# A decoder layer's token norms: the squares of the residual tiles summed over tiles by TensorE instead of GpSimd

**Profile.** The page is one execution under the profiler, slowest core; times in us unless marked ns, Lnnn a source line. Parts: engine busy times, 40 slices in busy tenths (PEclk is TensorE's granted clock), DMA queues, the critical chain, the costliest instruction groups (busy, mean ns, idle before and its releaser), DMA issues.

```text
span 2863.8 us, 51854 instructions
## 1 busy us (share of the span) xinstructions
PE 2747.4 (96%) x21777; PEld 2545.1 (89%) x21777; DVE 1389.0 (49%) x1714; ACT 1049.8 (37%) x1066; POOL 105.5 (4%) x118
## 2 busy tenths in 40 slices
PE   6799999999999999999998999989999999999998
PEld 2499989999999888899986999878799999999998
DVE  0444445444445655556645555454544445444455
ACT  1333333333334423533322444333433333333343
POOL 0000000000002000000001000001000000000021
PEclk8799999999999999999999999999999999999999
DMA  9766665666665767423355566666666545555453
GB/s 375 276 250 233 252 222 181 225 250 231 227 231 176 266 258 299 142 104 114 108 200 185 203 230 232 238 242 234 243 237 252 180 151 178 203 179 177 162 169 137
DMA packets 93640, 604.97 MB, mean 211 GB/s; under 512 B 10560, under 2 KB 10688, under 8 KB 35152
## 3 DMA queue, kind: packets, MB, share of 16 engines
q1 hardware_dynamic: 88720, 582.06, 56.3%
q0 software_dynamic: 4368, 19.94, 1.9%
q10 hardware_dynamic: 432, 1.21, 0.1%
HBM read 590.55 MB, written 12.62 MB: 211 GB/s over the span
## 4 chain that ended last, share of the span: by engine, by line
PE 86%; DMA 6%; DVE 3%; ACT 3%; issue 2%; POOL 0%; DVEq 0%; ACTq 0%; SPq 0%
PE acc L1794 24%; PE acc L1795 23%; PE acc L1802 22%; PE mp L1867 4%; DMA out_delta_s<-tbuf 2%; DMA raw<-in_ada 2%; PE acc L2023 2%; PE acc L2022 2%; ACT whi L771 2%; PE acc L2028 2%; DMA raw<-in_win 1%; DVE wlo L1176 1%; PE mp L2096 1%; PE mp L2088 1%; PE mp L1877 1%
## 5 line engine op out<-in xcount | busy, mean ns | idle before, releaser
L1176 DVE TENSOR_TENSOR wlo<-raw,whi 128x2048 fp32r<-128x2048 f32 (+2 forms) x445 | 930.8, 2092 | 860.5 <-ACT whi L771 860.3
L1794 PE MATMUL acc<-xhi,whi 128*128 128x264 f32 x4064 | 1024.5, 289 | 15.9 <-ACT whi L771 15.9
L1795 PE MATMUL acc<-xlo,whi 128*128 128x264 f32 x4064 | 1009.7, 286 | 0.0
L771 ACT ACTIVATE whi<-raw 128x2048 fp32r<-128x2048 f32 (+2 forms) x445 | 777.5, 1747 | 558.8 <-PE acc L1802 404.5
L1794 PEld LDWEIGHTS acc<-xhi,whi 128*128 128x128 f32 x4064 | 770.9, 190 | 93.9 <-issue 84.5
L1795 PEld LDWEIGHTS acc<-xlo,whi 128*128 128x128 f32 x4064 | 772.2, 190 | 0.1
L1802 PE MATMUL acc<-xhi,wlo 128*128 128x264 f32 x4064 | 532.0, 284 | 0.0
L1802 PEld LDWEIGHTS acc<-xhi,wlo 128*128 128x128 f32 x4064 | 506.4, 188 | 0.1
L1794 PE MATMUL acc<-uhi,whi 128*128 128x264 f32 x1408 | 349.8, 285 | 6.0 <-DVE ulo L1310 6.0
L1795 PE MATMUL acc<-ulo,whi 128*128 128x264 f32 x1408 | 349.3, 285 | 0.0
L1794 PEld LDWEIGHTS acc<-uhi,whi 128*128 128x128 f32 x1408 | 265.8, 189 | 6.6 <-issue 6.6
(11 more groups left out here) (342 smaller groups left out, 1901.0 us busy)
## 6 DMA issues: line engine op xcount, KB each, us to landing
raw<-in_up SPq DMA_DIRECT2D x176, 1024.0 KB, 5.0
raw<-in_ada SPq DMA_DIRECT2D x144, 1024.0 KB, 6.5
raw<-in_down SPq DMA_DIRECT2D x128, 704.0 KB, 4.1
raw<-in_win SPq DMA_DIRECT2D x69, 1024.0 KB, 6.9
raw<-in_wgate SPq DMA_DIRECT2D x32, 1024.0 KB, 4.9
raw<-in_wout SPq DMA_DIRECT2D x16, 1024.0 KB, 5.6
raw<-in_wproj SPq DMA_DIRECT2D x24, 512.0 KB, 4.4
raw<-in_cache SPq DMA_DIRECT2D x12, 1024.0 KB, 6.0
```

The source lines that it names most:

```text
L771: act.activation(whi[:, s.slot(SPLIT), 0:width], raw[:, r.slot(RAW), 0:width], ACT.Copy)\
L1176: v.tensor_tensor(wlo[:, s.slot(SPLIT), 0:width], raw[:, r.slot(RAW), 0:width], whi[:, s.slot(SPLIT), 0:width].bitcast(F32), ALU.subtract)\
L1794: mm(dst, w, xh, start=starts and k == 0, stop=False)
L1795: mm(dst, w, xl, start=False, stop=False)
```

**Starting point.**

- median of three: 2865.16 us (2863.05 to 2865.72)
- profiled execution: 2865.72 us, span 2863.8 us
- PE busy: 2747.4 us, 96% of the span
- DVE, ACT, POOL busy: 1389.0, 1049.8, 105.5 us
- chain that ended last: PE 86%, DMA 6%, DVE 3%, ACT 3%
- L716 POOL adds into sacc: 32, 1936 ns each on average

**Reference program.**

```python
def rmsnorm(x, g):
    xf = x.astype(F32)
    xf = xf * lax.rsqrt(jnp.mean(xf * xf, axis=-1, keepdims=True) + NORM_EPS)
    return (xf * g.astype(F32)).astype(x.dtype)

def trunk(x, c, pos, states, p):
    ...
        h = h + 0.5 * gt1[:, None] * swiglu(modulate(h, p['norm_ffn1'][l], sh1, sc1),
                                            p['w_ffn1_up'][l], p['w_ffn1_down'][l])
    ...
        y, nh, ns, nkv = mixer(modulate(h, p['norm_mix'][l], shm, scm), pos, conv_hist, s0, kv_bufs, p, l)
        h = h + gtm[:, None] * y
        h = h + 0.5 * gt2[:, None] * swiglu(modulate(h, p['norm_ffn2'][l], sh2, sc2),
                                            p['w_ffn2_up'][l], p['w_ffn2_down'][l])
    ...
    return rmsnorm(h, p['norm_final']), new_states
```

**Modification.** The additions on GpSimd and their totals are taken out. TensorE instead multiplies each square with the matrix of ones as soon as the program order lets it, and accumulates over the 16 tiles in PSUM (mp bank 0): in the down projections the square of tile q-1 is summed between the two panels of tile q, in the output projection after the panel of the next tile. The square of the last tile is summed at the end of the stage, as before. ScalarE waits for the count of these matmuls instead of the count of additions before it writes a square buffer again. In the down stages the first of the four rounds of the loop is written out, since its first tile has no square to sum.

```diff
--- before.py
+++ after.py
@@ -182,6 +182,7 @@
 SLOT = 3 * G
 W_A, W_B = H * P, 2 * S * P
 SH1, SC1, GT1, SHM, SCM, GTM, SH2, SC2, GT2 = (KD * i for i in range(NMOD))
+N_SQ = 2 * KD
 T_FF1, T_OUT, T_FF2 = 0, 2 * KD, 3 * KD
 
 W_Z, W_BA, W_DWA = CT, CT + H, CT + H + 1
@@ -293,7 +294,6 @@
         ntemp = cursor[0]
         sq = place("sq", [2, NT], F32, ntemp)
         t1 = place("t1", [2, T])
-        sacc = place("sacc", [NT])
         out = place("out", [KD, NT], F32, body)
 
         h_at = xhi_at - 4 * KD * NT
@@ -400,7 +400,6 @@
         blo = place("blo", [S, NT], F32R, oB_at)
         mgd = place("mgd", [4, NT], F32, body + 4 * NT * (G + 6), oT_at)
         sqo = place("sqo", [2, NT], F32, body)
-        sacco = place("sacco", [NT])
 
         def gates(q, n=1):
             return gt_lo[:, q:q + n, :] if q < KD else gt_hi[:, q - KD:q - KD + n, :]
@@ -450,7 +449,6 @@
         h_tile = sem("h_tile")
         sample_gated = sem("sample_gated")
         square_ready = sem("square_ready")
-        square_added = sem("square_added")
         square_summed = sem("square_summed")
         root_ready = sem("root_ready")
         norm_ready = sem("norm_ready")
@@ -705,19 +703,6 @@
             nc.gpsimd.tensor_tensor(both[:, :, :], pick[:, 0, :, :], pick[:, 1, :, :], ALU.add)\
               .then_inc(picks_ready, 1)
 
-            def add_squares(n, buf, total):
-
-                done = (KD + 2) * n
-                nc.gpsimd.memset(buf[:, 1, :], 0.0).then_inc(square_added, 1)
-                nc.gpsimd.memset(total[:, :], 0.0).then_inc(square_added, 1)
-                for q in range(KD):
-                    pool.wait_ge(square_ready, KD * (n + 1) + q)
-                    pool.wait_ge(square_added, done + q + 2)
-                    nc.gpsimd.tensor_tensor(total[:, :], total[:, :], buf[:, (q + 1) % 2, :], ALU.add)\
-                      .then_inc(square_added, 1)
-
-            pool.wait_ge(square_summed, KD)
-            add_squares(0, sq, sacc)
             pool.wait_ge(x_lo, N_FIRST + KD + 1)
             pool.dma_start(spill, h[:, :, :]).then_inc(h_spilled, 16)
             pool.dma_start(stc[:, :, :, :], t["stc"]).then_inc(hist_loaded, 16)
@@ -753,9 +738,6 @@
                     .then_inc(v_stored, 16)
             pool.wait_ge(merged_ready, KD // 4)
             pool.dma_start(h[:, :, :], spill).then_inc(h_loaded, 16)
-            add_squares(1, sqo, sacco)
-            pool.wait_ge(square_summed, KD + 4)
-            add_squares(2, sq, sacc)
 
 
         @block.scalar
@@ -816,10 +798,10 @@
                     act.activation(xhi[:, k, 0:T], t1[:, k % 2, :], ACT.Identity,
                                    bias=mod[:, SH1 + k, 0:1]).then_inc(x_hi, 1)
 
-            def tile_square(buf, n, t0, q, i, stride=4):
+            def tile_square(buf, q0, t0, q, i, stride=4):
 
                 act.wait_ge(h_tile, seq(t0 + q + 1, stride, i).val())
-                act.wait_ge(square_added, seq((KD + 2) * n + 2 + q, stride, i).val())
+                act.wait_ge(square_summed, seq(q0 + q - 1, stride, i).val())
                 k = slice(stride * i + q, stride * i + q + 1) if isinstance(i, int) else bass.ds(i * stride + q, 1)
                 act.activation(buf[:, q % 2:q % 2 + 1, :], h[:, k, :], ACT.Square).then_inc(square_ready, 1)
 
@@ -864,7 +846,7 @@
                 sd = s0 + UP
                 shift = r0 + sum(len(body) * rounds for body, rounds in plan) - sd
 
-                nq, t0 = (2, T_FF2 + KD) if n else (0, T_FF1 + KD)
+                q0, t0 = (N_SQ + KD, T_FF2 + KD) if n else (KD, T_FF1 + KD)
 
                 def down(i, k):
                     split_hi(seq(sd + 2 + k, 8, i), shift, DOWN * P if k < 6 else PANEL)
@@ -875,15 +857,15 @@
                     for k in range(8):
                         down(i, k)
                         if o and k % 2:
-                            tile_square(sq, nq, t0, k // 2, i)
+                            tile_square(sq, q0, t0, k // 2, i)
                 if last:
                     for k in range(8):
                         if k < 6:
                             down(3, k)
                         if k % 2:
-                            tile_square(sq, nq, t0, k // 2, 3)
+                            tile_square(sq, q0, t0, k // 2, 3)
                 if o:
-                    root(KD + 2 * nq + 2)
+                    root(q0 + KD)
 
 
             act.dma_start(cin[:, :, :], t["c"]).then_inc(cond_loaded, 16)
@@ -1156,9 +1138,9 @@
                     for k in range(per):
                         if k == per - 1:
                             copy_rows(seq(G_OUT + g, 1, i), seq(R_OUT + r + last_ada(body), raws, i))
-                        tile_square(sqo, 1, T_OUT, k, i, per)
+                        tile_square(sqo, N_SQ, T_OUT, k, i, per)
                         split_hi(seq(S_OUT + p + 2 + k, per, i), seq(R_OUT + r + spot(body, k + 2), raws, i))
-            root(KD + 4)
+            root(N_SQ + KD)
             norm(2, SH2, G_N2, R_N2)
             for o in range(2):
                 ffn(1, o, S_FF2 + o * FF_HALF, r_ff2(o), A_FF2 + o * A_FF_HALF, FF2_PLANS[o], G_FF2, o == 1)
@@ -1888,12 +1870,10 @@
                     mm(mp[:, 0, 0:NT], ones, sq[:, k % 2, :], start=k == 0, stop=k == KD - 1)\
                         .then_inc(square_summed, 1)
 
-            def total_squares(buf, total, n):
-
-                pe.wait_ge(square_added, (KD + 2) * (n + 1))
-                mm(mp[:, 0, 0:NT], ones, total[:, :], start=True, stop=False).then_inc(square_summed, 1)
-                pe.wait_ge(square_ready, KD * (n + 2))
-                mm(mp[:, 0, 0:NT], ones, buf[:, 1, :], start=False, stop=True).then_inc(square_summed, 1)
+            def tile_sum(buf, q0, q, i, first=False, last=False, stride=4):
+
+                pe.wait_ge(square_ready, seq(q0 + q + 1, stride, i).val())
+                mm(mp[:, 0, 0:NT], ones, buf[:, q % 2, :], start=first, stop=last).then_inc(square_summed, 1)
 
             def panels(body, s0, r0, a0, g0, i, ready=None, r_first=None, behind=None):
 
@@ -1933,18 +1913,22 @@
                 pe.wait_ge(hidden_lo, (2 * n + o + 1) * HALF)
                 sd, ad = s0 + UP, a0 + UP
                 shift = r0 + sum(len(body) * rounds for body, rounds in plan) - sd
-
-                def down(i):
+                q0 = N_SQ + KD if n else KD
+
+                def down(i, first=False):
                     for q in range(4):
                         s, a = seq(sd + 2 * q, 8, i), seq(ad + q, 4, i)
                         fresh(a)
                         panel(s, shift, [(to(a), us[0:DOWN], True, False)])
+                        if o and not (first and q == 0):
+                            tile_sum(sq, q0, q - 1, i, first=first and q == 1)
                         panel(s + 1, shift, [(to(a), us[DOWN:HALF], False, True)])
 
-                with pe.Fori(0, 4) as i:
+                down(0, True)
+                with pe.Fori(1, 4) as i:
                     down(i)
                 if o:
-                    total_squares(sq, sacc, 2 if n else 0)
+                    tile_sum(sq, q0, 3, 3, last=True)
 
             pe.wait_ge(cond_ready, 1)
             for g in range(G_FIRST):
@@ -2315,6 +2299,10 @@
             def first_round(i):
                 return isinstance(i, int) and i == 0
 
+            def out_sums(x, i):
+                if x or not first_round(i):
+                    tile_sum(sqo, N_SQ, x - 1, i, first=first_round(i) and x == 1, stride=8)
+
             def out_body(i):
                 g, p = seq(G_OUT, 1, i), 0
                 for k, x in enumerate(WIDE):
@@ -2326,12 +2314,14 @@
                         walk(At(S_OUT), r, At(A_OUT), merged_lo, lambda k: k // 2 + 1)
                     else:
                         full(seq(S_OUT + x, 8, i), r, seq(A_OUT + x, 8, i), xs)
+                    if x is not None:
+                        out_sums(x, i)
                 fold(g)
 
             out_body(0)
             with pe.Fori(1, 2) as i:
                 out_body(i)
-            total_squares(sqo, sacco, 1)
+            tile_sum(sqo, N_SQ, 7, 1, last=True, stride=8)
             behind = early(G_N2, R_N2)
             for o in range(2):
                 ffn(1, o, S_FF2 + o * FF_HALF, r_ff2(o), A_FF2 + o * A_FF_HALF, FF2_PLANS[o], G_FF2,
```

**Estimate beforehand.** The prediction took TensorE as the limit where the change acts and added 45 matmuls at 0.445 us, 20.0 us, to 2865.2 us, with nothing back for GpSimd's additions. That gave 2885.2 us, range 2880 to 2891 us.

**Outcome.** Slower: a run takes 0.57% more time than it did.

The changed kernel takes 2880.55 us (median of five, 2877.1 to 2881.08) against 2863.05 us for the kernel before in the same comparison: ratio 1.0057, 95% interval 1.0044 to 1.0072, or 16.3 us slower (0.0057 x 2863). The profiled execution took 2882.23 us with a span of 2880.3 us.

What follows compares the result with a forecast made beforehand.

Steps and rivals of the forecast that it cites:

- TensorE is the limit in these stages: Down projections: TensorE busy 97.00 of 97 us and 100.00 of 100 us at full clock; output projection 130.49 of 138 us.
- The additions were free, so nothing comes back for them: GpSimd's additions: nothing on the path waited for them, so removing them gives back nothing; the last square's matmul stays put.
- 45 sums at 0.445 us, 20.0 us, each a new matmul in a full stream: Three stages: 15 added matmuls of 264 plain fp32 columns in each, 45 x 0.445 = 20.0 us more.
- The lower case: Output projection: its idle time takes up its share of 6.7 us of added matmuls, giving about 2878.5 us.
- No new wait: Down projection: the previous tile's square stands at 2803.38 us, before TensorE would ask near 2805.4 us; only work is added.
- The fear that switching between the ones and the weights costs 0.1 us each time: TensorE in the three stages: each switch between matrix of ones and weights costs some 0.1 us, giving about 2890 us.
- The total, 2885.2 us: Whole kernel: 2865.2 + 20.0 = 2885.2 us, range 2880 to 2891 us; slower by over 0.2% given 0.94.
- The start of the sum, 2865.2 us: Whole kernel: the time before the change, 2865.2 us, to which the 20.0 us of added matmuls were added.

**Why the change made the kernel slower, and where the prediction missed.**

The main cause of the slower kernel (2880.55 against 2863.05 us, ratio 1.0057) is work added to the engine that sets the pace. The change took the additions of 45 squares from GpSimd, which nothing on the path waited for, and gave TensorE a 264-column plain fp32 matmul for each of them, in three stages whose stream of weight panels had hardly a gap. A tile of a down projection grew from 8.03 to 8.47 us. From the first to the last finished tile the three stages grew by 6.54, 6.36 and 6.54 us, 19.4 us together, and that difference repeated to 0.1 us in each of three traces that have these sums. With those matmuls left out, the two down projections were back at 120.40 and 120.08 us (before: 120.40 and 120.09 us); with each of them made twice, a tile took 8.96 us and the kernel 19.1 us more than the changed kernel.

- **TensorE is the limit in these stages: right.** It was busy 97.00 of 97 us and 100.00 of 100 us in the windows of the down projections, before and after.
- **The additions were free, so nothing comes back for them: right.** The end stayed as it was: from the last finished tile to the end of the span both kernels took 13.48 us. The changed kernel with the additions kept on top had the same stage lengths to 0.1 us, 357.94 against 357.90 us, and a ratio of 1.0053 against 1.0057 and 1.0067. GpSimd's work also took nothing from VectorE: the split of a down panel took 1626 ns on average in the first down stage before and after. It was the other way round. An addition took 2015 ns on average in the first down stage and 754 ns in the output projection; in the last down stage the timeline has one (2803.45 to 2805.33 us, 1.88 us) beside a split (2803.09 to 2804.71 us), and in the output projection one (1954.50 to 1955.26 us) that no split overlaps. "GPSIMD Engine Reference", section 8 (Key points), of the Trainium skill says that GpSimd shares its SBUF interfaces with VectorE and contends with VectorE's instructions that have two SBUF inputs; by that rule, the trace agrees that the two meet, with the numbers above, and here it was GpSimd that paid. The lines, three of the kernel before and one of the changed kernel (all but the second from the first down stage):

```profile
L716 POOL TENSOR_TENSOR sacc<-sacc,sq 128x264 f32<-128x264 f32 x15 | 30.2, 2015 | 862.3 <-ACT sq L824 862.3
L716 POOL TENSOR_TENSOR sacco<-sacco,sqo 128x264 f32<-128x264 f32 x16 | 12.1, 754 | 99.6 <-ACT sqo L824 99.5
L1176 DVE TENSOR_TENSOR wlo<-raw,whi 128x1408 fp32r<-128x1408 f32 x23 | 37.4, 1626 | 28.1 <-ACT whi L771 28.1
L1158 DVE TENSOR_TENSOR wlo<-raw,whi 128x1408 fp32r<-128x1408 f32 x22 | 35.8, 1626 | 27.7 <-ACT whi L753 27.7
```

- **45 sums at 0.445 us, 20.0 us, each a new matmul in a full stream: right in mechanism and nearly in size.** The price is 0.436 us a sum in the down projections (6.54 / 15) and 0.454 us in the output projection (6.36 / 14). One of the 45 was not on the path: the last but one sum of the output projection comes after the last panel, while the last square is still being made. 44 sums make 19.4 us.
- **The lower case, that idle time of the output projection takes up its share of 6.7 us: it did not.** That stage grew by 6.36 us, from 97.97 to 104.33 us.
- **No new wait: right.** In the last down projection a square was ready at 2817.26 us and taken at 2819.38 us.
- **The fear that switching between the ones and the weights costs 0.1 us each time: it does not.** A second sum directly behind the first, with nothing switched, cost 0.49 us a tile, no less than the first.
- **The total, 2885.2 us, with a range of 2880 to 2891 us: missed, in the step that put the time outside of the sums at no change.** To find the first tile, which has no square to sum, the change also wrote out the first of the four rounds of the down loop, and the prediction gave that no term. The kernel before with the loop written out and nothing else took 0.9980 of its time (0.9970 to 0.9989), 5.7 us less, between 3.2 and 8.6 us. The kernel with only the last square of each stage summed, which has this loop too, took 0.9984. The median time less the three stage lengths was 2524.6 to 2527.7 us in five medians of the kernel before and 2520.0 to 2524.4 us in seven medians of kernels with the written-out loop, whether GpSimd's additions were left out or not. So the 19.4 us of added work came out as 16.3 us in one comparison (12.6 to 20.6 us) and as 19.2 us in another (14.9 to 23.8 us); neither interval alone excludes the 20.0 us of the sum, and it is the kernel with the loop alone that shows the gain. Only 1.0 us of it was found: TensorE waits 5.0 us instead of 6.0 us in total at its four entries into a down projection. Where the other microseconds come from stays open.
- **The start of the sum, 2865.2 us: a part of the miss that is no mechanism.** It was the median of three executions of the kernel before; with two more it was 2863.05 us. Of the 4.6 us between 2885.2 and 2880.55 us, 2.1 us are this, 0.6 us the size of the sums, and 1.9 us what the rest of the kernel gave back by these medians. Counted by the ratio, 1.0057 x 2863.05 = 2879.4 us, the time lies just under the range, whose lower end also left out the prediction's own lower case of 2878.5 us.

On the format: "FP8 and Floating Point Precision", TensorE Precision Notes, of the Trainium skill says that true fp32 takes four passes through the array. The trace agrees in size: a plain fp32 matmul of 264 columns takes 0.44 us of the stream in two records, and one in fp32r, one record, stands 0.12 us from the next, so the ratio is 3.6. With the squares and the ones in fp32r the two down projections grew by 1.33 us each instead of 6.54 us, 0.09 us a sum, and the kernel took 0.9993 of the time before (0.9982 to 1.0004), its written-out loop included.

**What to carry to other kernels.**

An instruction saved on an engine that nothing waits for was worth nothing here, and one added to the full engine cost its whole distance from start to start: count those, from rows of the same shape and format, and ignore the busy time of the engine that was relieved. If small sums must go onto TensorE, their format decides: one in fp32r, with the squares rounded to it, cost a fifth of one in plain fp32 here (0.09 against 0.44 us). Read the diff for what comes along with its purpose: a loop round written out, with no arithmetic changed, took 5.7 us off (3.2 to 8.6 us), beside a main effect of 19.4 us.

**What the runs showed that was not expected.**

- A loop's form shows at its entry. TensorE's first matmul started 0.28 us sooner after its releaser where the first round was written out (0.76 against 0.48 us after the start of VectorE's write of the last hidden tile, ulo).
- The lengths of stages with the same TensorE work repeat to 0.1 us from trace to trace, with one exception (0.7 us more in the output projection of the kernel with only the last square summed), while the first tile of all was finished at 417.9 and 421.1 us in two traces of one and the same kernel. Small changes are better read from stage lengths than from the span.
- At the start of a down projection of the last block, right after a wait of TensorE, the granted clock can drop to its lower level. At the second one in the kernel with the loop written out, where the wait was 1.76 us and the first matmul came at 2720.62 us:

```profile
core 0: us, PE busy (x) PEld busy (x) DVE busy (x) ACT busy (x) POOL busy (x), PEclk, DMA share, GB/s
2720.00:2722.00 2.00, 1.38 (x8) 1.38 (x9) 0.63 (x2) 1.98 (x2) 0.00 (x0) 0.78 0.56 222
2722.00:2724.00 2.00, 2.00 (x11) 2.00 (x11) 2.00 (x1) 1.27 (x2) 0.00 (x0) 0.50 0.00 0
2724.00:2726.00 2.00, 2.00 (x16) 2.00 (x16) 0.09 (x1) 0.00 (x0) 0.00 (x0) 0.87 0.34 73
```

In the window from 2722 us the clock is 0.50, that is 1.2 GHz, and 11 matmuls pass in 2 us, where the kernel before passed 18 in its own window from 2722 us at 1.00 after a wait of 2.03 us. In the two traces of the kernel before, this stage's first tile was finished 9.88 us after the start of the last ulo write without the drop and 11.40 us with it, so a drop cost 1.5 us. The drop is there without the change too: the first trace of the kernel before had one at the first down projection of that block, the second trace one at the second. Both traces of the changed kernel had it at both, and the kernel with every square summed twice at neither, so what decides it in this kernel stays open.
